# Mixers of a hybrid decoder block: one query-decay exponential, work moved off ScalarE, state sums over full chunk pairs, a new phase order

## The diff under test

Seven things are changed, all in the mixers.

- The queries for the product with the state were scaled with their own exponential of the running decay (Ec, tile qe). Now the queries scaled from the middle of each chunk (Ea, tile qt) are used there as well, and GpSimd multiplies the state by the decay at the middle of the chunk while it casts it; `el` holds that second column.
- The copy of the turned keys from PSUM (kdT) goes from ScalarE to VectorE.
- The square for the norm goes from ScalarE to GpSimd, and its tile shares memory with the masked scores.
- The sums over keys and values of each chunk used 64 rows and 128 columns per matmul, even and odd chunks in separate phases. Now GpSimd first writes the values of two chunks side by side with zeros in the other chunk's rows (v2), and one matmul of 128 rows and 256 columns gives the sums of both.
- The scores of two ticks form one phase; in diagonal ticks all four products of keys and queries come ahead of the decay and mask terms.
- The waits are adapted to the new readers and writers.
- The table of phase times is new throughout, and has an entry for each of the 16 blocks where twelve entries served before. Its numbers are not shown.

```diff
-        for key, t in TABLE[(0, 4, 4, 8)[p] + j].items():
+        for key, t in TABLE[n].items():
...
-        at["S", t], at["E", t], at["V", t] = t - 1 - t % 2 + 0.002, t + 0.152, t + 0.752
+        at["E", t], at["V", t] = t + 0.152, t + 0.752
+        if t % 2 == 0:
+            at["S", t] = t - 1 + 0.002
...
+                v2 = M("v2", [128, 5, 256], BF16)
-                Ec = M("Ec", [128, 514], F32)
-                el = [M("el%d" % i, [128, 10], F32) for i in range(2)]
+                el = [M("el%d" % i, [128, 10, 2], F32) for i in range(2)]
+                osq = stb
...
+                def pool_values_split(e, n):
+
+                    if n:
+                        for m in range(3):
+                            once(e, st_ps, n - 1, m)
+                    else:
+                        e.wait_ge(*misc.past("vhalf"))
+                    for i in range(1, 4):
+                        once(e, proj, "vi", n, i // 2, i % 2)
+                    for x in range(2):
+                        e.tensor_scalar(out=v2[:, :, 128 * x:128 * x + 128], in0=vt[n % 2][:, 3:8, :], scalar1=vhalf[:, x:x + 1],
+                                        scalar2=None, op0=ALU.mult).then_inc(*v_split(n, x))
...
-                    e.tensor_copy(out=Sbf[:, a:b, :], in_=Sal[:, a:b, :]).then_inc(*state_b(n, k))
+                    e.tensor_tensor(out=Sbf[:, a:b, :], in0=Sal[:, a:b, :], in1=el[n % 2][:, a:b, 0:1].broadcast_to([128, b - a, 128]),
+                                    op=ALU.mult).then_inc(*state_b(n, k))
+
+                def pool_square(e, n):
+                    e.wait_ge(*o_sb.past(n))
+                    e.tensor_tensor(out=osq[:], in0=osb[:], in1=osb[:], op=ALU.mult).then_inc(*o_sq(n))
...
+                    bank_at = {}
+                    for u in (t, t + 1):
+                        kt, off, diag = step(n, s + u - t)
                         for x in range(2):
-                            h = 2 * p + x
-                            e.matmul(ps[i[x]][:, 0:512 - off], sel[:, 128 * h:128 * h + 128], F2[j][:, off:512], start=False, stop=False)
-                            e.matmul(ps[i[x]][:, 0:128], ident, cst[:, C_TRI:C_TRI + 128], start=False, stop=True).then_inc(*s_ps(t, x))
+                            i, before = sring.next(p_exp, u, x)
+                            if before:
+                                e.wait_ge(*before[0].past(*before[1]))
+                            bank_at[u, x] = i
+                        for x in range(2):
+                            r = slice(64 * x, 64 * x + 64)
+                            mm = e.matmul(ps[bank_at[u, x]][:, 0:512 - off], KT[p % 2][r, 128 * kt:128 * kt + 128],
+                                          QT[n % 2][r, off:512], start=True, stop=not diag)
+                            if not diag:
+                                mm.then_inc(*s_ps(u, x))
+                    if not diag:
+                        return
+                    for u in (t, t + 1):
+                        kt, off, diag = step(n, s + u - t)
+                        for x in range(2):
+                            h, i = 2 * p + x, bank_at[u, x]
+                            e.matmul(ps[i][:, 0:512 - off], sel[:, 128 * h:128 * h + 128], F2[j][:, off:512], start=False, stop=False)
+                            e.matmul(ps[i][:, 0:128], ident, cst[:, C_TRI:C_TRI + 128], start=False, stop=True).then_inc(*s_ps(u, x))
...
-                def pe_sum(e, n, s):
-                    p = n // 4
-                    pt = bank("st", n, s // 4)[:, 128 * (s % 4):128 * (s % 4) + 128]
-                    v = vt[n % 2]
-                    if s == 0:
-                        for t in range(4):
-                            r = slice(0, 128 if t < 3 else 64)
-                            mm = e.matmul(pt, kdT[r, t, :], v[r, t, :], start=(t == 0), stop=(t == 3))
-                    else:
-                        c = 6 + s
-                        r = slice(64 * (c % 2), 64 * (c % 2) + 64)
-                        mm = e.matmul(pt, kdT[r, c // 2, :], v[r, c // 2, :])
-                    return mm
-
                 def pe_sums(e, n, k):
-                    take(e, ("st", n, k), *((state, n, 4 * k + 3) if k < 2 else (hfin, "o", n)))
+
+                    pt = take(e, ("st", n, k), *((state, n, 4 * k + 3) if k < 2 else (hfin, "o", n)))
                     if k == 0:
                         e.wait_ge(*kdT_sb.past(n))
-                        for i in range(4):
-                            once(e, proj, "vi", n, i // 2, i % 2)
-                    for s in ((0, 2), (4, 6), (8,))[k]:
-                        mm = pe_sum(e, n, s)
+                        e.wait_ge(*v_split.past(n, 1))
+                        once(e, proj, "vi", n, 0, 0)
+                        once(e, proj, "vi", n, 0, 1)
+                        e.matmul(pt[:, 0:256], kdT[:, 3, :], v2[:, 0, :], start=True, stop=False, skip_group_check=True)
+                        for t in range(3):
+                            e.matmul(pt[:, 0:128], kdT[:, t, :], vt[n % 2][:, t, :], start=False, stop=(t == 2), skip_group_check=True)
+                    for i in ((1,), (2, 3), (4,))[k]:
+                        c = 256 * (i % 2) if k < 2 else 0
+                        mm = e.matmul(pt[:, c:c + 256], kdT[:, 3 + i, :], v2[:, i, :], skip_group_check=True)
                     if k == 2:
-                        e.wait_ge(*qtd.past("t", n))
-                        mm = e.matmul(bank("st", n, 2)[64:128, 256:258], ktl[:, 0:64], qt[:, 0:2])
-                    mm.then_inc(*st_ps("e", n, k))
-
-                def pe_sums_odd(e, n, k):
-                    e.wait_ge(*st_ps.past("e", n, k))
-                    for s in ((1, 3), (5, 7), (9,))[k]:
-                        mm = pe_sum(e, n, s)
+                        e.wait_ge(*qtd.past(n))
+                        mm = e.matmul(pt[:, 256:258], ktl[:, 0:128], qt[:, 0:2], skip_group_check=True)
                     mm.then_inc(*st_ps(n, k))
...
-                        mm = e.matmul(pt[:, 64 * m:64 * m + 64], Sbf[:, 2 + m, :], qe[:, 2 + 64 * m:66 + 64 * m], start=False,
+                        mm = e.matmul(pt[:, 64 * m:64 * m + 64], Sbf[:, 2 + m, :], qt[:, 2 + 64 * m:66 + 64 * m], start=False,
                                       stop=True, skip_group_check=True)
...
-                    e.activation(out=el[n % 2][:], in_=chunks(R3[:])[:, 6:16, 63], func=AF.Exp).then_inc(*ends(n))
+                        for k in range(3):
+                            e.wait_ge(*state_b.past(n - 2, k))
+                    e.activation(out=el[n % 2][:], in_=chunks(R3[:])[:, 6:16, 31:64:32], func=AF.Exp).then_inc(*ends(n))
...
-                    e.activation(out=Ec[:], in_=R3[:, 510:1024], func=AF.Exp).then_inc(*e_cum(n))
...
-                def act_keys_turned(e, n):
-                    e.wait_ge(*kt_ps.past(n))
-                    if n:
-                        e.wait_ge(*st_ps.past(n - 1, 2))
-                    e.activation(out=kdT[:].rearrange("p t n -> p (t n)"), in_=pb[bank_of["T", n]][:, :], func=AF.Copy).then_inc(*kdT_sb(n))
-
-                def act_square(e, n):
-                    e.wait_ge(*o_sb.past(n))
-                    if n:
-                        e.wait_ge(*ss_ps.past(n - 1))
-                    e.activation(out=osq[:], in_=osb[:], func=AF.Square).then_inc(*o_sq(n))
 
...
+                def dve_keys_turned(e, n):
+                    e.wait_ge(*kt_ps.past(n))
+                    if n:
+                        for m in range(3):
+                            once(e, st_ps, n - 1, m)
+                    e.tensor_copy(out=kdT[:].rearrange("p t n -> p (t n)"), in_=pb[bank_of["T", n]][:, :]).then_inc(*kdT_sb(n))
...
-                def dve_qe(e, n):
-                    p, j = n // 4, n % 4
-                    e.wait_ge(*e_cum.past(n))
-                    once(e, q_sb, n)
-                    once(e, hp_sb, p)
-                    if n:
                         e.wait_ge(*o_ps.past(n - 1))
                         e.wait_ge(*ho_ps.past(n - 1))
-                    e.tensor_tensor(out=qe[:, 0:2], in0=qh[:, p, 2 * j:2 * j + 2], in1=Ec[:, 0:2], op=ALU.mult)
-                    e.tensor_tensor(out=qe[:, 2:514], in0=qr[:], in1=Ec[:, 2:514], op=ALU.mult).then_inc(*qtd("e", n))
+                    e.tensor_tensor(out=qt[:, 0:2], in0=qh[:, p, 2 * j:2 * j + 2], in1=Ea[:, 0:2], op=ALU.mult)
+                    e.tensor_tensor(out=qt[:, 2:514], in0=qr[:], in1=Ea[:, 2:514], op=ALU.mult).then_inc(*qtd(n))
 
                 def dve_chunk_scores(e, n):
```

More of the change, by code:

```diff
@@ new lines @@
+    {("f_d", 0): -19.596, ("f", 0): -18.443, ("ge",): -18.352, ("k_d", 0): -17.782, ("k", 0): -16.546, ("vi_d", 0, 1): -16.294,
+     ("kf",): -16.133, ("s1",): -9.604, ("s2",): -9.537, ("vi", 0, 1): -9.424, ("vi_d", 1, 1): -8.991, ("gz",): -8.07,
+     ("vi_d", 0, 0): -8.04, ("f_d", 1): -7.967, ("gs",): -7.711, ("g_d",): -7.596, ("vi", 1, 1): -7.497, ("vi_d", 1, 0): -7.188,
```

(67 more changed lines are left out.)

217 lines of the change are left out of this document (97 added, 120 removed), and 119 rows, old and new, of the table TABLE.

## The program it belongs to

```python
def _forgetting_attention(q, k, v, log_f):      # q, k, v (4, 8, 4096, 64)
    c = jnp.cumsum(log_f, axis=-1)
    logits = einsum('bhqd,bhkd->bhqk', q, k) / 8 + c[..., :, None] - c[..., None, :]
    p = softmax(where(causal, logits, -inf)); return einsum('bhqk,bhkd->bhqd', p, v)

def _hgrn2_chunkwise(q, k, v, log_f):           # (4, 4, 4096, 128), chunks of 64
    def step(state, inp):
        qc, kc, vc, lfc = inp
        cum = jnp.cumsum(lfc, axis=-2)
        decay = exp(where(tri, cum[:, :, :, None, :] - cum[:, :, None, :, :], -inf))
        o_intra = einsum('bhts,bhsv->bhtv', einsum('bhtd,bhsd,bhtsd->bhts', qc, kc, decay), vc)
        o_inter = einsum('bhtd,bhdv->bhtv', qc * exp(cum), state)
        last = cum[:, :, -1, :]
        k_dec = kc * exp(last[:, :, None, :] - cum)
        new_state = exp(last)[..., None] * state + einsum('bhsd,bhsv->bhdv', k_dec, vc)
        return new_state, o_intra + o_inter

o = o * rsqrt(mean(square(o), -1) + 1e-6) * norm_g          # then times silu(gate)
x = layer_norm(ALPHA * x + concat([fox_o, o * silu(g)]) @ w_out)
```

## Where the time went without the edit

| engine | busy us, whole span | share | instructions |
|---|---|---|---|
| TensorE (PE) | 1335.4 | 93% | 10837 |
| ScalarE (ACT) | 928.2 | 64% | 1601 |
| VectorE (DVE) | 897.7 | 62% | 1771 |
| GpSimd (POOL) | 319.6 | 22% | 365 |

### One profiled run, no edit

The page is one execution under the profiler, slowest core; times in us unless marked ns, Lnnn a source line. Parts: engine busy times, 40 slices in busy tenths (PEclk is TensorE's granted clock), DMA queues, the critical chain, the costliest instruction groups (busy, mean ns, idle before and its releaser), DMA issues.

```text
span 1440.0 us, 34290 instructions; the slowest of 8 cores (1424.3 to 1440.0 us)
## 1 busy us (share of the span) xinstructions
PE 1335.4 (93%) x10837; PEld 762.5 (53%) x10837; DVE 897.7 (62%) x1771; ACT 928.2 (64%) x1601; POOL 319.6 (22%) x365
## 2 busy tenths in 40 slices
PE   2899999999999999987797899999999999989997
PEld 1566655666566666554354444445555555544443
DVE  1676655665567566652576245988888888844434
ACT  0288886998799878996475144887666666631111
POOL 1212231241123221221010000005445444420000
PEclk9999999999999999985899899999999999999999
DMA  9573133620462333130876310233333343312332
GB/s 145 90 121 61 31 61 60 111 50 16 86 107 36 61 60 61 31 60 8 184 159 125 61 23 15 118 147 53 60 52 60 53 66 51 62 52 101 105 117 103
DMA packets 29819, 108.75 MB, mean 76 GB/s; under 512 B 3560, under 2 KB 3944, under 8 KB 24400
## 3 DMA queue, kind: packets, MB, share of 16 engines
q0 software_dynamic: 19696, 69.61, 29.7%
q1 hardware_dynamic: 9952, 36.95, 7.5%
HBM read 159.37 MB, written 16.78 MB: 122 GB/s over the span
## 4 chain that ended last, share of the span: by engine, by line
PE 44%; DMA 2%; ACT 2%; issue 2%; DVE 2%; POOLq 0%; ACTq 0%; POOL 0%; DVEq 0%
PE ps L1592 21%; PE ps L1524 15%; PE ps L1547 4%; DMA at_WU<-wslab 2%; PE ps L1576 1%; PE ps L1558 1%; ACT at_junk L1649 1%; DVE at_y L1778 1%; ACT at_xb L1661 0%; PE ps L1534 0%; PE ps L1569 0%; PE ps L1508 0%; PE ps L1504 0%; ACT at_XT L1668 0%; DVE at_st L1782 0%
## 5 line engine op out<-in xcount | busy, mean ns | idle before, releaser
L906 ACT ACTIVATE sb_PT<-ps,sb_Bk 128x512 bf16<-128x512 f32 (+3 forms) x640 | 372.3, 663 | 56.6 <-PE ps L623 40.6
L1592 PE MATMUL ps<-at_XT,at_WU 128*128 128x413 bf16 (+1 forms) x1760 | 309.1, 338 | 0.9 <-DVE at_TA L1846 0.9
L1592 PEld LDWEIGHTS ps<-at_XT,at_WU 128*128 128x128 bf16 x1760 | 171.5, 98 | 137.4 <-issue 1.3
L1846 DVE SCALAR_TENSOR_TENSOR at_TG<-ps,sb_pp,at_TG 128x411 f32<-128x411 f32 (+1 forms) x220 | 140.9, 640 | 51.4 <-ACT at_TG L1730 51.4
L1493 POOL TENSOR_TENSOR at_H<-at_TG,at_TA 128x411 bf16<-128x411 f32 (+1 forms) x110 | 116.4, 1058 | 252.8 <-ACT at_TG L1738 252.7
L1524 PE MATMUL ps<-at_WD,at_H 128*128 128x512 bf16 x704 | 154.9, 384 | 4.7 <-POOL at_H L1493 4.7
L1846 DVE SCALAR_TENSOR_TENSOR at_TA<-ps,sb_pp,at_TA 128x411 f32<-128x411 f32 (+1 forms) x220 | 139.8, 635 | 5.4 <-ACT at_TA L1730 5.4
L650 PE MATMUL ps<-sb_V,sb_PT 128*128 128x65 bf16 x2368 | 127.8, 197 | 4.9 <-ACT sb_PT L906 2.8
L650 PEld LDWEIGHTS ps<-sb_V,sb_PT 128*128 128x128 bf16 x2368 | 104.5, 100 | 48.7 <-issue 26.4
L709 PE MATMUL ps<-sb_WA,at_xb 128*128 128x256 bf16 x1024 | 123.5, 275 | 1.8 <-DVE sb_KT L1077 0.6
L1730 ACT ACTIVATE at_TG<-ps,sb_pp 128x411 f32<-128x411 f32 (+1 forms) x110 | 76.6, 696 | 73.1 <-PE ps L1592 73.1
(11 more groups left out here) (225 smaller groups left out, 2017.6 us busy)
## 6 DMA issues: line engine op xcount, KB each, us to landing
at_xb<-xP POOLq DMA_DIRECT2D x32, 1024.0 KB, 9.4
at_WU<-wslab POOLq DMA_DIRECT2D x68, 256.0 KB, 4.4
at_xin<-xn SPq DMA_DIRECT2D x16, 512.0 KB, 4.6
x2s<-at_X SPq DMA_DIRECT2D x16, 512.0 KB, 2.7
at_xo_in<-x2s SPq DMA_DIRECT2D x16, 512.0 KB, 4.1
out<-at_xo SPq DMA_DIRECT2D x16, 512.0 KB, 2.9
at_WD<-w_down POOLq DMA_DIRECT2D x22, 256.0 KB, 3.6
sb_WB<-winB POOLq DMA_DIRECT2D x4, 1024.0 KB, 13.7
```

The source lines that it names most:

```text
L906: e.activation(out=PT[no % NPT][:, 0:512 - off], in_=ps[sring.of.get((t, x), 0)][:, 0:512 - off], func=AF.Exp, scale=0.125, bias=Bk[j][:, ...
L1592: mm = e.matmul(ps[k][:, 0:w], WU[n % 4][:, c, :], XT[:, c, 411 * j:411 * j + w], start=(c == 0), stop=(c == NCH - 1))
L1846: e.scalar_tensor_tensor(out=buf[:, 0:m], in0=ps[ring.of.get(("u", i, j, br), 0)][:, c0:c0 + m], scalar=pp[:, cw:cw + 1], in1=buf[:, 0:m], ...
```

## Timing with the edit

New time over old: 1.0089, so slower.

The changed kernel takes 1452.49 us (median; 1450.81 to 1474.2 over four runs; the longest falls in a disturbed state of the chip, which the ratios here leave out). The kernel before took 1438.89 us beside it on the same chip. The ratio is 1.0089, with a 95% interval of 1.0073 to 1.0106, or 12.8 us slower. The forecast was 1424 us, within 1410 to 1438.

A forecast was written before the change was run, and what follows sets the result against it. The prediction took TensorE to bound the mixers up to about 576 us and ScalarE to set the pace after about 600 us. Savings of 6 + 6 + 2 + 1 = 15 us off 1438.7 gave 1424 us, range 1410 to 1438.

The forecast's parts named there:

- Up to 576 us TensorE is the bound.: In the mixers up to about 576 us TensorE was taken as the limit, busy 70.07 of 72 us from 504.
- Wide sums and fewer changes of layout save 8 us of TensorE.: In the mixers: 6 us saved by state sums without odd phases, 2 us by diagonal ticks changing row layout less often.
- ScalarE's 37 us are worth 6 us at the end: ScalarE loses 37.1 us over 16 blocks; about 7 us lies in the last 80 us, counted as 6 us saved.
- The 2 us for changes of layout: In the mixers' diagonal ticks, TensorE changing its row layout less often was to save 2 us.
- GpSimd, busy 14.17 of 72 us, has room.: In the TensorE-bound window from 504 us, GpSimd was taken to have room for the added work, at no cost.
- VectorE swaps one copy for the query product it loses.: In the mixers VectorE gains one copy and loses one query product; no gain or cost was counted.
- The new order may take 1 us.: In the mixers the new phase order was to take perhaps 1 us of what little TensorE idles.
- The strongest way to the other side: TensorE stops for GpSimd's fixed-order work some 1 us in each of 16 blocks, ScalarE gain lost: about 1447 us; slower 0.09.

## Review

### Why the prediction was wrong

**Main cause of the outcome.** TensorE bounds the mixers and stands idle in them 23 us longer: 37.2 + 9.85 us where it was 18.0 + 6.1 (up to the middle of the last block, and from there on). Phases run in a fixed order on each engine, so TensorE stops when an operand is late. The stops come from two sides:

- Work moved between TensorE and its operands. GpSimd does 132.3 us of split, square and scaled state, where it did 27.7 us of casts, and the stops for GpSimd grew from 1.0 to 12.5 us: 7.1 for the scaled state, 3.6 for the split, 1.1 for the square. Of the 7.1, some 3.5 are there with the old code in the new order too.
- The new order of the phases. Stops for VectorE grew from 8.3 to 19.4 us, and the key copy that VectorE got has only 0.7 of them. Four products whose operations weren't changed (attention output, values, output gate, queries) went from 3.4 to 13.0 us. With the new code in the old order they have 2.4, with the old code in the new order 14.1: they come with the order. The old order isn't better for the new code, since there the key copy and the square cost 15.4 us of stops (1.8 in the new one), and the kernel takes 27.6 us more than before instead of 12.8.

Stops for ScalarE grew from 7.5 to only 9.4. In the first part the sum closes: 19.2 us more idle; 9.9 us less busy, which is 14.9 us less work at full clock and 5.0 us given back because 13.3 us instead of 3.4 were spent at the lower clock (half of the difference, if TensorE was busy then). Together that is 19.2 - 9.9 = 9.3 us, where the span grew by 9.6. The last part grew by 4.2 us, and 1.7 us were gained before the first exponential.

Point by point:

- *Up to 576 us TensorE is the bound.* Right, and it decides the case: there each stop of TensorE is paid in full, and the sum charged nothing for stops.
- *Wide sums and fewer changes of layout save 8 us of TensorE.* The direction was right and the size too small: at full clock the first part lost some 14.9 us of work. The products of keys and queries, sent four together in diagonal ticks, went from 106.2 to 99.4 us, and the sums from 31.2 to 24.9. The 2 us for changes of layout stand on no row, and no run separates them. With the half-row sums put back the changed kernel took another 27 us, far more than these 6.3 us of work, as the order wasn't made for the odd phases.
- *ScalarE's 37 us are worth 6 us at the end, as some three blocks' worth (7 us) lies there.* This failed. On the core read, only 2.9 us of the three operations stood after 600 us in the kernel before, less than half of the 6 us counted. ScalarE got its relief (26 us less busy in the first part), but its idle time ahead of the attention exponentials rose from 56.6 to 94.9 us on the profiled cores, for scores that weren't there. At the end, where it was to pay, ScalarE is busy 9.82 of 12 us where it was busy 11.82, and the last part takes 47.15 us instead of 42.95. The clock wasn't kept up either: 24.2 us at the lower level against 22.2.
- *"GpSimd, busy 14.17 of 72 us, has room."* This is the step that failed first. The number was right, the conclusion not: room in busy time isn't punctuality, and the sum put TensorE's waiting for the moved work at nothing, where stops for GpSimd grew by 11.5 us. The split was given no duration; it takes 1987 ns a piece, 32 times, and 534 ns on VectorE. With it there, the kernel is at +8.1 instead of +12.8 us, so about 4.8 us of the loss (1 to 9 by the intervals) belong to that place. The Trainium skill, GPSIMD Engine Reference, section Engine selection, puts GpSimd at about half VectorE's speed for elementwise work with two inputs and "roughly line-rate" with one. The one-input split here is 3.7 times slower than on VectorE, so the measurement decides.
- *"VectorE swaps one copy for the query product it loses."* Right in busy time (687 ns for 683), and in the new order nearly right in place: TensorE stops for the copy for 0.7 us, where it was 0.4 us on ScalarE. In the old order it isn't: moving this copy alone made the kernel 13.4 us slower, and TensorE's stops for VectorE went from 8.3 to 14.5 us.
- *The new order may take 1 us.* This failed as well. Against the order of before it is worth some 15 us for the new code and costs 74.7 us for the old, so it is fitted to the code and is no gain of its own. It didn't take from the little that TensorE idled but added to it: about 10 us of stops for products whose operations weren't changed.
- *The strongest way to the other side*, TensorE stopping about 1 us a block for GpSimd, 1447 us. This came nearest, and half of the mechanism is in it. The stops for GpSimd grew by 11.5 us, less than its 16; what it left out are the stops for VectorE (+11.1 us, most of them the order's) and the time at the lower clock (5.0 us). A slower kernel had been given a chance of 0.09.

What is shown and what isn't: that the loss is TensorE's idle time, and for whom it stops, is read from the traces; that each part costs time when tried by itself in the old order is measured (wide sums with split 17.4 us, one decay exponential 6.8, key copy 13.4, and 12.9 for the square together with new places for GpSimd's phases). How the 12.8 us of the whole change divide among the parts and the order isn't settled beyond the split's 4.8: moving the square back to ScalarE as well didn't help but cost some 5 us, and the parts don't add (50.5 us singly, 27.6 together in the same order). Why the new order makes the four unchanged products late is open too: it may ask for them earlier, or VectorE may be later with them. An order that serves the new code without these stops was not tried. For the single decay exponential, which makes the cast of the state longer (590 to 884 ns), TensorE's idle time grew by only 3.1 us, so its 6.8 us aren't explained in full.

### What to carry to other kernels

Where one engine is the bound and every engine works through a fixed list, cost a moved operation by its lateness: how long after its input is ready it ends on the new engine, what stands ahead of it in that engine's list, and when the bounding engine asks for it. Busy shares don't answer that: in the kernel with the wide sums and the split alone, GpSimd was idle for 18.45 us and still held TensorE up for 6.6. Relief of an engine that isn't the bound was worth nothing here, and an order fitted to one set of operations wasn't fitted once they moved: single moves in the old order cost 7 to 17 us, more than they saved. Where code and order change together, run each with the other one's old form, and list the bounding engine's stops by the product that it waits for. That list shows which stops come with the order (here those for products that nobody had touched), and a total by engine doesn't.

### What the runs showed of the hardware

- **More stops came with more time at the lower clock, but not one to one.** After TensorE's 3.02 us stop at 283.7 us the granted clock was 0.51 for 3.5 us; after a 6.6 us stop in the kernel with the wide sums alone it was 0.50 for the 6 us that were looked at. Yet the changed kernel has such a stretch at 437 us with no stop over 1 us near it. Time at the lower level in the first part rose in every variant that had more idle time (3.4 us before; 13.3 after; 44.4 with the old code in the new order, 54.3 us idle), but not in step with it: 17.1 us with the square on GpSimd, where TensorE is idle for 24.1 us of that part, and 10.9 with the split on VectorE, where it is idle for 32.8.
- **VectorE's products of two SBUF operands are held up by a GpSimd product beside them.** In the changed kernel they went from 792 to 1200 ns and from 713 to 1150 ns on average. The second takes 0.68 us in eleven of 16 cases and up to 2.84 us where it meets GpSimd's product of the decayed keys (2.36 us in most cases, 2.79 in this one), and one copy from PSUM beside that product stayed at 0.69. The kernel before has the same GpSimd product; the new order puts these two of VectorE's products beside it nine times, the old one three times. With the old code in the new order, and no split or square on GpSimd, they took 1034 and 1220 ns; with the split added in the old order 822 and 716. So it is which operations meet that counts, not how many there are. The Trainium skill, GPSIMD Engine Reference, section Key points, says that GpSimd shares its SBUF interfaces with VectorE, with contention for instructions with two SBUF inputs; the traces agree (0.68 us alone, 2.84 us beside GpSimd's product).
